# Layer 1's attention in steps of one score bank, three steps ahead, with spread projections and shared denominators

**Profiler page.** One profiled execution on the slowest core, in us unless ns is written; L12 is line 12 of the kernel. 1 busy time (PEld: TensorE's weight loads), 2 busy tenths in 40 slices (PEclk: granted clock), 3 DMA queues, 4 the chain that ended last, 5 costly groups with the idle time before them and its releaser, 6 DMA issues.

```text
span 1763.6 us, 25898 instructions; the slowest of 8 cores (1757.4 to 1763.6 us)
## 1 busy us (share of the span) xinstructions
PE 1624.7 (92%) x8408; PEld 763.5 (43%) x8408; DVE 814.8 (46%) x1167; ACT 904.0 (51%) x1694; POOL 96.2 (5%) x116
## 2 busy tenths in 40 slices
PE   4899799998999998998999997887999999999998
PEld 2444344443444443443444443444444444444443
DVE  5568745554941334543543536543683142241422
ACT  5546689997941344444443556557783032231321
POOL 0100000000002001000000111000000000000000
PEclk9899999999999999999999998999999999999999
DMA  9999999999999753454453440001514354454542
GB/s 280 115 118 108 155 110 108 108 160 173 126 221 206 203 191 120 147 212 143 144 176 135 151 148 24 13 1 48 179 53 174 144 198 160 167 185 150 194 164 96
DMA packets 84067, 251.66 MB, mean 143 GB/s; under 512 B 7889, under 2 KB 53730, under 8 KB 64610
## 3 DMA queue, kind: packets, MB, share of 16 engines
q1 hardware_dynamic: 35296, 195.63, 33.5%
q0 software_dynamic: 48448, 54.37, 26.3%
q10 hardware_dynamic: 194, 0.02, 0.0%
HBM read 279.69 MB, written 61.87 MB: 194 GB/s over the span
## 4 chain that ended last, share of the span: by engine, by line
PE 75%; ACT 10%; issue 6%; DVE 5%; DMA 2%; ACTq 0%; DVEq 0%; SPq 0%
PE psum L1005 23%; PE psum L965 22%; PE psum L867 3%; PE psum L850 3%; PE psum L905 3%; PE psum L739 3%; PE psum L1050 2%; ACT arena L1159 2%; PE psum L757 2%; PE psum L1097 2%; PE psum L929 2%; ACT arena L1500 1%; PE psum L726 1%; PE psum L667 1%; PE psum L1073 1%
## 5 line engine op out<-in xcount | busy, mean ns | idle before, releaser
L965 PE MATMUL psum<-hT,wbuf 128*128 128x512 bf16 x2048 | 449.0, 381 | 1.7 <-DVE arena L1847 1.7
L1005 PE MATMUL psum<-wbuf,mixT 128*128 128x512 bf16 x2048 | 448.7, 380 | 0.0
L1005 PEld LDWEIGHTS psum<-wbuf,mixT 128*128 128x128 bf16 x2048 | 200.6, 98 | 240.6 <-issue 2.0
L965 PEld LDWEIGHTS psum<-hT,wbuf 128*128 128x128 bf16 x2048 | 200.2, 98 | 240.4 <-issue 4.7
L1870 DVE TENSOR_TENSOR mixT<-ftmp 128x512 bf16<-128x512 f32 x256 | 176.2, 691 | 245.9 <-ACT ftmp L1427 245.9
L1427 ACT ACTIVATE ftmp<-psum 128x512 f32<-128x512 f32 x256 | 151.9, 597 | 260.4 <-PE psum L965 258.8
L1324 ACT ACTIVATE arena<-psum,ncum_p 128x512 bf16<-128x512 f32 (+1 forms) x320 | 171.8, 660 | 12.4 <-PE psum L852 7.2
L867 PE MATMUL psum<-arena,x_tm 128*128 128x512 bf16 (+1 forms) x320 | 111.7, 350 | 12.4 <-DVE arena L1740 5.7
L905 PE MATMUL psum<-wbuf,mixT 128*128 128x512 bf16 x512 | 118.1, 387 | 1.4 <-issue 1.3
L1500 ACT ACTIVATE arena<-psum 128x1024 bf16<-128x1024 f32 (+2 forms) x88 | 72.0, 844 | 56.1 <-PE psum L1076 38.1
L1607 DVE SCALAR_TENSOR_TENSOR arena<-x_tm,sr,arena 128x1024 bf16<-128x1024 f32 x64 | 81.7, 1279 | 40.6 <-ACT sr L1166 21.0
(11 more groups left out here) (185 smaller groups left out, 1888.1 us busy)
## 6 DMA issues: line engine op xcount, KB each, us to landing
wbuf<-wsb SPq DMA_DIRECT2D x145, 1024.0 KB, 4.9
wsb<-w_up POOLq DMA_DIRECT2D x16, 1024.0 KB, 49.1
wsb<-w_dn POOLq DMA_DIRECT2D x16, 1024.0 KB, 56.5
x_tm<-x SPq DMA_DIRECT2D x28, 512.0 KB, 16.4
xsp<-x_tm SPq DMA_DIRECT2D x16, 512.0 KB, 8.3
x_tm<-xsp SPq DMA_DIRECT2D x16, 512.0 KB, 13.1
wsb<-w_in POOLq DMA_DIRECT2D x7, 1024.0 KB, 39.4
out<-x_tm POOLq DMA_DIRECT2D x12, 512.0 KB, 5.7
```

What stands on the lines that cost most here:

```text
L965: ins = e.matmul(banks[(2, 0, 1)[f % 3]][:, :], lhsT=wb(i)[:, c, tok(f % 4)], rhs=hT[:, c, blk(n)], start=(c == 0), stop=(c == 7))
L1005: ins = e.matmul(banks[4 + t4][:, :], lhsT=uT[:, f, tok(t4)], rhs=wb(i)[:, f8, :], start=(fg == 0 and f8 == 0), stop=(fg == 3 and f8 == 7))
```

**Starting point.**

| what | us |
|---|---|
| time, median of 3 (lowest to highest) | 1769.82 (1767.68 to 1770.35) |
| the profiled execution: time / span of its slowest core, core 6 | 1765.18 / 1763.6 |
| spans of the 8 cores | 1757.4 to 1763.6 |
| first exponential of the attention starts / last starts | 1074.6 / 1243.9 |
| PE waits at the PV matmuls for the exponentials (L1097 for L1500), 28 times | 31.0 |
| exponentials L1500, 128x256: 8 of 376 ns | 3.0 |
| denominators L1510 and L1515: 14 passes of 2048 columns / 8 of 512 (627 ns each) | 26.7 / 5.0 |
| ACT from 1072 to 1247, the recurrent branch with its table loads (L1381 to L1409) | 15.4 |
| DVE copies of the PV result (L1959), 689 ns each; there are 32 | 22 |

**Reference program.**

```python
CHUNK = 64; CA_HEADS = 8; CA_HEAD_DIM = 64; CA_LEFT_CHUNKS = 8; REL_CLIP = 128

def chunk_rel_attention(q, k, v, rel_bias):
    # each chunk of 64 queries reads its own chunk and the 8 before it
    ...
    s = jnp.einsum('bcqhd,bckhd->bchqk', qc, k_band).astype(f32) * (CA_HEAD_DIM ** -0.5)
    ...
    rel = jnp.clip(pad + qi[:, None] - kj[None, :], -REL_CLIP, REL_CLIP) + REL_CLIP
    bias = rel_bias.astype(f32)[:, rel]
    s = jnp.where(valid, s + bias[None, None], jnp.finfo(f32).min)
    p = jax.nn.softmax(s, axis=-1)
    o = jnp.einsum('bchqk,bckhd->bcqhd', p.astype(v.dtype), v_band)

def reference(x, ...):
    for layer in range(2):
        h = rmsnorm(x, norm_w[layer, 0])
        ...
            proj = h @ w_in_odd[j]
            c_q, c_k, c_v, d_gate, d_in = _split(proj, ODD_SIZES)
            out_c = chunk_rel_attention(c_q, c_k, c_v, rel_bias[j])
            out_d = rglru_mixer(d_gate, d_in, ...)
            mix = jnp.concatenate([out_c, out_d], axis=-1) @ w_out_odd[j]
        x = x + rmsnorm(mix, norm_w[layer, 1])
        h = rmsnorm(x, norm_w[layer, 2])
        x = x + rmsnorm(sq_relu_mlp(h, w_mlp_up[layer], w_mlp_down[layer]), norm_w[layer, 3])
```

**Patch.** The steps become 18 a head of at most 512 columns (one bank), 144 in all, with four buffers of scores (banks 2 to 5) and four of exponentials. PE issues the scores of step K and then the PV matmuls of step K - 3 (LAG is 3, as in layer 0's attention). The 24 projection groups of heads 2 to 7 are issued matmul by matmul over the steps from K = 17 on, by a table CFEED. DVE copies numerators and denominators of two heads into one buffer each of 128 partitions (ca_n, ca_d), with two copies of 64 partitions in place of one of 128; logarithm, exponential and product then run for two heads together, in blocks of 512 columns. The buffer den goes, which lets four tiles of x be loaded back early in place of two. Of the diff, some of the removed lines and the changed waits for x are left out.

```diff
@@ -287,9 +287,8 @@
         RR = [car.take([512], F32) for _ in range(2)]
         II = car.take([512], F32)
         MM = car.take([512], F32)
-        den = Carver(2 * 4096, xz, 4 * 4096).take([T], F32)
         lru_out = [Carver(t * 4096, xz, (t + 1) * 4096).take([4, 512], BF16) for t in (0, 4, 5)]
-        stage = [Carver(t * 4096, xz, (t + 2) * 4096).take([T], F32) for t in (4, 12)]
+        ca_n, ca_d = [Carver(t * 4096, xz, (t + 2) * 4096).take([T], F32) for t in (4, 12)]
         v2 = Carver(6 * 4096, xz, 12 * 4096).take([NT * 4, 3, 64], BF16)
         kT2 = [Carver(t * 4096, xz, (t + 1) * 4096).take([T], BF16) for t in (14, 15)]
@@ -302,7 +301,7 @@
             return lru_out[b][:, c, :] if b < 3 else mixT[:, 4 + c, blk(3)]
         car = Carver()
-        PT5 = [car.take([1024], BF16) for _ in range(2)]
+        PT5 = [car.take([512], BF16) for _ in range(4)]
         qT2 = [car.take([2, T], BF16)]
         car = Carver(4 * 4096)
         XH = car.take([3 + 512], F32)
@@ -352,20 +351,33 @@
         for nb in range(NB):
             b = 4 * nb
             if nb == 0:
-                CA_UNITS += [(nb, 1024, [(0, 0, 4, 0), (1, 1, 3, 512), (3, 3, 1, 896)]), (nb, 256, [(2, 2, 2, 0)])]
+                CA_UNITS += [(nb, 512, [(0, 0, 4, 0)]), (nb, 512, [(1, 1, 3, 0), (3, 3, 1, 384)]), (nb, 256, [(2, 2, 2, 0)])]
             else:
-                CA_UNITS += [(nb, 1024, [(b, 0, 4, 0), (b - 1, 0, 4, 512)]),
-                             (nb, 1024, [(b - 4, 0, 1, 0), (b - 2, 0, 3, 128), (b - 3, 0, 2, 512), (b + 2, 2, 2, 768)]),
+                CA_UNITS += [(nb, 512, [(b, 0, 4, 0)]), (nb, 512, [(b - 1, 0, 4, 0)]),
+                             (nb, 512, [(b - 4, 0, 1, 0), (b - 2, 0, 3, 128)]), (nb, 512, [(b - 3, 0, 2, 0), (b + 2, 2, 2, 256)]),
                              (nb, 512, [(b + 1, 1, 3, 0), (b + 3, 3, 1, 384)])]
         CU = len(CA_UNITS)
+        N_CA = 8 * CU
+        CA_START = [min(i for i, un in enumerate(CA_UNITS) if un[0] == nb) for nb in range(NB)]
         CA_END = [max(i for i, un in enumerate(CA_UNITS) if un[0] == nb) + 1 for nb in range(NB)]
+
         GBANK = (3, 1, 2, 0)
-        CA_P = {(0, 10): (1, 0, 0)}
...
+        CGROUPS = [(hp, n, which) for hp in range(1, 4) for n in range(NB) for which in range(2)]
+        CFEED = [0] * N_CA
+        _due = [2 * CU * hp + CA_START[n] - 2 for hp, n, which in CGROUPS]
+        _need = [8 * (i + 1) for i in range(24)]
+        _at, _given = CU - 1, 0
+        while _given < 192:
+            _i = max((i for i in range(24) if _need[i] > _given), key=lambda i: ((_need[i] - _given) / max(1, _due[i] - _at), -i))
+            for _K in range(_at, _due[_i]):
+                CFEED[_K] += (_need[_i] - _given) * (_K + 1 - _at) // (_due[_i] - _at) - (_need[_i] - _given) * (_K - _at) // (_due[_i] - _at)
+            _at, _given = _due[_i], _need[_i]
+        assert sum(CFEED) == 192
+        CFED = [sum(CFEED[:K]) for K in range(N_CA + 1)]
+        CEVAC_AT = {}
+        for _i, _g in enumerate(CGROUPS):
+            _K = min(K for K in range(N_CA) if CFED[K + 1] >= 8 * (_i + 1))
+            CEVAC_AT.setdefault(_K, []).append(_g)
         def x_bank(it):
             return banks[GBANK[it % 4] if it < 12 else it % 2]
@@ -498,7 +510,9 @@
                     load(L_OUT[1, 0])
                     load(L_OUT[1, 1])
                     sp.wait_ge(S["mg"], 16)
-                    e.dma_start(out=x_tm[:, 1, :], in_=xsp[tok(1), :]).then_inc(s_x0[1], 16)
+                    sp.wait_ge(S["hl"], 16)
+                    for tt in range(1, 4):
+                        e.dma_start(out=x_tm[:, tt, :], in_=xsp[tok(tt), :]).then_inc(s_x0[tt], 16)
                 for n in range(NB):
                     for f in range(8):
                         load(L_UP[l, n, f])
@@ -887,14 +901,14 @@
                     else:
                         pe.wait_ge(S["ii"], 16)
                         pe.wait_ge(S["cqe"], 32)
-                        pe.wait_ge(S["cpt"], 8 * CU)
+                        pe.wait_ge(S["cpt"], N_CA)
                     for c in range(8):
                         if l == 0 and c < 4:
                             pe.wait_ge(S["fin2"], 4 * (tt // 4) + c + 1)
                         elif l == 0:
                             pe.wait_ge(S["mx"], 4 * (c - 4) + tt // 4 + 1)
                         elif c < 4:
-                            pe.wait_ge(S["cmx"], 2 * c + 2 if c < 3 else 8 + tt // 4)
+                            pe.wait_ge(S["cmx"], 4 * c + tt // 4 + 1)
                         else:
                             pe.wait_ge(S["mo"], 16 * 3)
                             pe.wait_ge(S["mg"], 16)
@@ -1036,7 +1050,7 @@
                     ins = e.matmul(banks[tt % 3][:, :], lhsT=hT[:, c, tok(tt)], rhs=wb(LCV)[:, c, :], start=(c == 0), stop=(c == 7))
                 ins.then_inc(S["cvp"], 1)
-            def ca_proj(hp, n, which):
+            def ca_proj_one(hp, n, which, c):
                 k = 8 * hp + 2 * n + which
                 i = (LCQ, LCK)[which]
                 pe.wait_ge(*w_at(i))
@@ -1046,27 +1060,29 @@
                     pe.wait_ge(S["ii"], k + 7)
                 else:
                     pe.wait_ge(S["cqe"], k - 1)
+                ins = e.matmul(banks[(6 if hp == 0 else 0) + which][:, :], lhsT=wb(i)[:, c, tok(hp)], rhs=hT[:, c, blk(n)], start=(c == 0), stop=(c == 7))
+                if c == 7:
+                    ins.then_inc(S["cp"], 1)
+
+            def ca_proj(hp, n, which):
                 for c in range(8):
-                    ins = e.matmul(banks[(6 if hp == 0 else 0) + which][:, :], lhsT=wb(i)[:, c, tok(hp)], rhs=hT[:, c, blk(n)], start=(c == 0), stop=(c == 7))
-                ins.then_inc(S["cp"], 1)
-
-            def ca_qk(s, u):
+                    ca_proj_one(hp, n, which, c)
+
+            def ca_qk(K):
+                s, u = K // CU, K % CU
                 nb, width, pieces = CA_UNITS[u]
-                U = s * CU + u
                 hp = s // 2
-                bk = 2 + 2 * (U % 2)
+                out = banks[2 + K % 4]
                 pe.wait_ge(S["qz"], 4)
                 pe.wait_ge(S["relm"], 1)
                 pe.wait_ge(S["cqe"], 8 * hp + 2 * nb + 2)
-                if U >= 2:
-                    pe.wait_ge(S["cpt"], U - 1)
+                if K >= 4:
+                    pe.wait_ge(S["cpt"], K - 3)
                 else:
                     pe.wait_ge(S["m1"], POST[0, 3] + 16)
                     pe.wait_ge(S["gg"], 16)
                     pe.wait_ge(S["he"], PRE[1, 0] + 16)
-                for kt, t0, nt, col in pieces:
-                    out = banks[bk + col // 512]
-                    c0 = col % 512
+                for kt, t0, nt, c0 in pieces:
                     q0 = 4 * nb + t0
                     near = min(nt, 2 - (q0 - kt)) * 128 if q0 - kt < 2 else 0
                     far = q0 + nt - 1 - kt == 4
@@ -1080,21 +1096,21 @@
                         ins = e.matmul(out[:, c1 - 64:c1], lhsT=ident_b, rhs=negt, start=False, stop=True)
                 ins.then_inc(S["cqk"], 1)
-            def ca_pv(s, u):
+            def ca_pv(K):
+                s, u = K // CU, K % CU
                 nb, width, pieces = CA_UNITS[u]
-                U = s * CU + u
                 g = 4 * s + nb
                 pe.wait_ge(S["cvv"], 4 * nb + 4)
-                pe.wait_ge(S["cpt"], U + 1)
-                first = u == 0 or CA_UNITS[u - 1][0] != nb
-                last = CA_END[nb] == u + 1
+                pe.wait_ge(S["cpt"], K + 1)
+                first = u == CA_START[nb]
+                last = u + 1 == CA_END[nb]
                 if first:
                     if g >= 2:
                         pe.wait_ge(S["pvc"], g - 1)
                     else:
                         pe.wait_ge(S["cqe"], 8)
                 for kt, t0, nt, col in pieces:
-                    ins = e.matmul(banks[6 + g % 2][:, t0 * 128:(t0 + nt) * 128], lhsT=v_ones(kt, s), rhs=PT5[U % 2][:, col:col + nt * 128],
+                    ins = e.matmul(banks[6 + g % 2][:, t0 * 128:(t0 + nt) * 128], lhsT=v_ones(kt, s), rhs=PT5[K % 4][:, col:col + nt * 128],
                                    start=(first and (kt, t0) == pieces[0][0:2]), stop=(last and (kt, t0) == pieces[-1][0:2]))
                 ins.then_inc(S["cpv"], 1)
@@ -1130,20 +1146,17 @@
             ca_proj(0, 3, 0)
             lru_x(15)
             ca_proj(0, 3, 1)
-            ca_qk(0, 0)
...
+            for K in range(N_CA + LAG):
+                if K < N_CA:
+                    ca_qk(K)
+                    if K in (1, 4):
+                        lru_gate(14, K // 4)
+                    if K in (12, 15):
+                        lru_gate(15, (K - 12) // 3)
+                    for m in range(CFED[K], CFED[K + 1]):
+                        ca_proj_one(*CGROUPS[m // 8], m % 8)
+                if K >= LAG:
+                    ca_pv(K - LAG)
             out_proj(1)
             mlp(1)
@@ -1490,29 +1503,21 @@
                 act.wait_ge(S["xst"], 64 * 3)
```

(132 more changed lines are left out.)

6 lines of the change are left out of this document (2 added, 4 removed).

**Forecast.** No engine was full; PE and ACT waited for each other. New stage: 26 (head 0, ACT) + 90 (heads 1 to 5, PE) + 26 (heads 6 and 7, ACT) + 5 = 147 us for 174, 27 less; forecast 1744 us, range 1735 to 1756.

**Effect.** New time over old: 0.9779, so faster.

The changed kernel takes 1730.32 us (median of 4, 1729.18 to 1730.72) against 1770.09 us: 39.8 us less, ratio 0.9779 with a 95% interval of 0.976 to 0.9798. The predicted gain was 26 us.

A forecast was written before the change was run, and what follows sets the result against it.

The forecast's parts named there:

- the place and the way to the end: Layer 1's attention, about 1072 to 1246 us: 27 us less there, reaching the end because all that follows is bound by PE.
- the sum of the new stage, 147 us: Layer 1's attention: head 0, heads 1 to 5, heads 6 and 7, fill and tail make 147 us for 174.
- head 0: First attention head: follows ACT, 10.4 us of exponentials and about 15 of recurrence work and table loads, 26 us.
- heads 1 to 5: Middle attention heads: follow PE, 53 us plus 37 of spread projections, 90 us.
- heads 6 and 7: Last attention heads: follow ACT again, twice 10.4 + 2.5, 26 us.
- fill and tail: Fill and tail of the attention stage: 5 us.
- what the shared denominators are worth: ACT in the attention: about 12 us back, 32 passes of 512 columns at an estimated 0.6 us, 20 us in all.
- The way to a slower end: DVE's finer order in the attention stalls scores or PV in every block, kernel some 1778 us; chance of slower 0.03.
- The rise of the clock: Attention: PE's 137.06 us busy at a granted clock of 0.93 counted as 127.5 us at full clock.

**Why the prediction was right in its direction and too small in its size.**

**The main cause of the measured outcome.** The kernel got 39.8 us faster because PE (the matmul engine) hardly stands still any more waiting for ACT's exponentials in layer 1's attention: on core 6 its idle time there fell from 35.8 to 7.3 us and, with the granted clock up from 0.93 to 0.99, its busy time from 133.5 to 122.7 us. Two parts of the change do that, each for about half. Sharing the denominators, in passes of 512 columns, put into the kernel before alone gave 1747.0 us (ratio 0.9895). One-bank steps with the scores three steps ahead, and neither the shared denominators nor the spread projections, gave 1748.4 us (0.9894); the early loads of x are in that kernel too. Both with the spreading gave 1730.3 us (0.9779), so the two nearly add up. Spreading the projections adds nothing measurable beside a lead of three (1729.1 us without it). Differences between kernels timed on different chips carry an uncertainty of some 4 us.

**Right: the place and the way to the end.** The prediction put the gain into the 174 us of the attention and said that it would reach the end, as all behind it is bound by PE. Core 6 lost 39.3 us in the attention and 39.9 us in its span; over the 8 cores it was 34.9 us and 36.6 us on average.

**Wrong: the sum of the new stage, 147 us.** That sum was 26 us for head 0, 90 for heads 1 to 5, 26 for heads 6 and 7, and 5 for fill and tail. Measured on core 6 are 19.7, 86.5 and 23.8 us; with the 4.7 us of fill and tail of before (174.0 less 169.3) that is 134.7 us. All three terms were too large:

- Head 0, 6.3 us too large (4.3 to 5.4 us on the other cores), is the largest miss. It was said to follow ACT, with 10.4 us of exponentials and about 15 us of recurrence work and table loads. ACT's busy time in that head is only 18.24 us. It was 18.08 of 24.3 us in the kernel before already, so 26 us would have made this head slower than it was. The 15 us were all of the recurrence's instructions in a window of 175 us; some of them ran ahead of the first exponential (a table load and two passes from 1071.52 us on), and the last tile's logarithm and root run in head 1, under PE's work. What is left overlaps as the next point tells.
- Heads 6 and 7, 2.2 us too large. Each instruction of ACT was priced at its duration, 0.592 us for 512 columns. One after the other they overlap: four exponentials in a row take 2.05 us from the first start to the last end, so one starts every 0.48 us ((2.05 - 0.60) / 3). ACT's busy time in these two heads is 21.49 us, where the prediction had 25.8. The Trainium skill says so on the page "ScalarE: Activation LUTs", section "What ACT_TABLE_LOAD costs": back-to-back ACTIVATEs overlap by about 93 ns. This trace shows more, 0.60 - 0.48 = 0.12 us, and that is the figure used here.
- Heads 1 to 5, 3.5 us too large. They do follow PE, as said: 86.30 us busy of 86.5. PE's work at full clock was taken from a window that held 3.5 us of other PE work at its edges (137.06 us busy for 133.54 between the exponentials). At 0.93 of full speed that is 3.3 us over 8 heads, so 2 of the 3.5 us; the rest stays open. (The 192 projection matmuls, 512 columns at 2.4 GHz, are 41 us and not the 42 of the prediction.)

**Wrong: what the shared denominators are worth.** The prediction counted them as 12 us of ACT work that paid for narrower exponentials, and gave the gain to the three steps of lead. The lead is a real cause, but not the only one. Going back to one step of lead, with all the rest kept, gave 1740.2 us, only 9.9 us more. Going back to denominators of each head alone, with all the rest kept, gave 1747.7 us, 17.4 us more. A denominator pass over one head's 2048 columns takes 1.91 us and sits in ACT's queue in front of the exponentials, and PE, even with three steps in hand, was seen standing 1.29 and 1.92 us around a pair of them. Cutting the same passes into blocks of 512 columns, still head by head, gave 1738.9 us. So about half of the 17.4 us came back with the short passes, and the other half goes with their doubled number and with where they stand: six of them then fall into head 0, where ACT sets the pace (25.1 us on core 6 for 19.7). Length, number and place were not told apart further.

**Not named: that the parts stand in for each other.** The lead is worth 9.9 us with spread projections and shared denominators, 29.9 us with the projections in bursts of 8 matmuls (1759.0 to 1729.1) and 36.2 us with bursts and denominators of each head alone (1784.6 to 1748.4). Projection matmuls between scores and PV give ACT the same time that the lead gives: at a lead of one heads 1 to 5 took 86.7 us with spread projections and 105.5 us with bursts. One-bank steps without the lead, the spreading and the sharing made the kernel slower than before (1784.6 us, ratio 1.0089).

**The way to a slower end did not come.** The prediction gave a small chance to DVE's finer order of copies and products stalling PE. DVE is busy 88.96 of 130.0 us, and PE waits for it 3.3 us, once, at the first PV matmul of head 0 for the evacuation of a projection; before, it was 4.2 us once and 0.6.

**The clock.** The rise of the clock was in the sum, as PE's work at full clock. In heads 6 and 7 the granted clock went from 0.90 to 1.00 (the full 2.4 GHz) while PE's busy time in them went from 22.34 of 34.5 us to 22.53 of 23.8. That agrees with the Trainium skill, "TensorE: Matmul & The Clock Gate", section "What's actually happening", by which the clock follows how busy the array has been.

What stays open: why one-bank steps at a lead of one cost 16 us. The trace shows 50 waits of PE for the exponentials, where the kernel before has 27, and the doubled copies on DVE are in that kernel too; the two were not taken apart.

**What to carry to other kernels.**

When two engines hand steps to each other, look at what else sits in the queue of the one that answers: one long pass there (1.9 us here) must be covered by the lead, and cutting it into passes of a step's size, and filling all 128 partitions, was worth as much (about 20 us) as one-bank steps with three steps of lead. Smaller steps paid only where they bought lead: without it the kernel with them was 16 us slower. Independent work between the request and the use (here two projection matmuls a step) does the job of a lead; one of the two is enough, as the spreading added nothing measurable to a lead of three. And price an engine that runs without a gap by the distance between starts, and each piece of the path by the work that falls into it.

**What the runs showed of the hardware.**

ACT's passes cost the same on 64 and on 128 partitions (512 columns in float32: 626 to 628 ns on 64, 621 to 637 ns on 128), and so do DVE's copies out of PSUM (686 to 689 ns), so joining two heads halves ACT's part and splitting the copy doubles DVE's. In the dense stretch of the profiled execution all 8 cores had the full clock: core 0, for one, from 1100 to 1180 us in the changed kernel:

```profile
1100.00:1180.00 80.00, 79.80 (x568) 47.19 (x567) 53.31 (x79) 58.17 (x107) 2.19 (x2) 1.00 0.06 21
```

The Trainium skill, "TensorE: Matmul & The Clock Gate", section "Seeing it yourself", says to budget 1.95 GHz for sustained dense matmuls on all cores. Here all eight show 79.06 to 79.81 us busy at a granted clock of 1.00; for this execution the measurement decides.
